# Hybrid GLA/S5 decoder layer on eight cores: first x1 tiles of the FFN fetched on ScalarE's queue, overlays laid out anew, transfers and block 0 reordered

## The diff under test

It does four things. (1) The first four x1 tiles and the gain row for them are fetched by ScalarE's queue (`xfetch`), tile 1 and the gain row into new places over mixer tiles that are free early (`x1rE`, `gpreE`, `fhnE`), and their norms, transposes and copies get other slots. (2) Region R5 is laid out anew; gpre_row is loaded one stage later. (3) The weight conversions are spread over other slots, with none in stage 0, and the loads of xt and xf start later. (4) In block 0 the S5 input products `C` 2 and 3 come earlier on TensorE, and ScalarE's tables (START2) and `kmask` later.

```diff
-    r5 = overlay("R5", [("gpre_row", ..), ("x1r0", ..), ("x1r1", ..), ("fhn0", ..), ("fhn1", ..), ("h2T0", ..)],
+    r5 = overlay("R5", [("h2T0", ..), ("x1r0", ..), ("x1r1", ..), ("fhn0", ..), ("fhn1", ..), ("gpre_row", ..)],
...
     r2 = overlay("R2", [("actT", [NFF, GT], BF16), ("wgB", [8, FH], BF16)], setup,
+                 [("r2pad", [6944], F32), ("fhnE0", [D], BF16), ("fhnE1", [D], BF16), ("gpreE", [D], F32), ("x1rE", [D], F32)],
+    def X1(n):
+        return x1rE if n == 1 else x1r[n % 2]
+    def Fhn(n):
+        return fhnE[n % 2] if n < 4 else fhn[n % 2]
@@ pool_prog: conversions
         def CASTS(i):
-            for ft in range(4):
-                yield (4, 7, 11, 15)[ft]
-                g.wait_ge(*T.at("full", "C", i, ft))
-                convert()
-            if i < LAST:
-                for fh in range(2):
-                    yield (19, 25)[fh]
-                    g.wait_ge(*T.at("full", "u", i + 1, fh))
-                    convert()
-                for ti in range(2):
-                    yield (39, 41)[ti]
-                    g.wait_ge(*T.at("full", "kv", i + 1, ti))
-                    convert()
+            if i == 0:
+                return
+            if i == LAST:
+                yield 4
+                convert()
+                return
+            ... one each at C 2, C 3, u 0, q, k, each F, kv 0, kv 1 (and g 0 in stage 1)
@@ sp_prog: loads of xt and xf
         def NORM(b):
-            yield 2
+            yield 2 if b.idx <= 2 else 13.5
             if b.idx >= 1:
+                if b.idx > 2:
+                    s.wait_ge(*T.at("full", "C", b.idx - 2, 3))
         def BACK(b):
             yield 22
+            if b.idx >= 1 and b.idx + 2 < nb:
+                s.wait_ge(*T.at("full", "u", b.idx + 2, 0))
@@ sp_prog, TAIL
                 wload_ffn("wg", 0, wgs[0], wg_b)
                 wload_ffn("wu", 0, wus[0], wu_b)
-                yield 24
-                s.wait_ge(*T.at("carry", LAST))
-                s.wait_ge(*T.at("full", "C", LAST, 3))
-                s.wait_ge(*T.at("attT", LAST))
-                s.dma_start(out=gpre_row, ...)
-                xload(0)
-                xload(1)
-                yield 37
-                xload(2)
-                xload(3)
                 return
             yield 0
             s.wait_ge(*T.at("Hpb", LAST))
             s.wait_ge(*T.at("mixg", LAST))
+            s.dma_start(out=gpre_row, ...)
+            s.wait_ge(*T.at("ftr", 3))
             wload_ffn("wg", 1, wgs[1], wg_b)
@@ pe_prog
         def MIDS(b):
-                yield (3.5, 3.6, 9, 13)[ft]
+                yield (3.5, 3.6, 5, 8.5)[ft] if b.first else (3.5, 3.6, 9, 13)[ft]
         def TAIL(i):
             if i == LAST:
-                for n in range(2):
-                    yield (40, 42)[n]
+                for n in range(4):
+                    yield (29, 29.1, 37, 37.1)[n]
                     tr(n)
                 return
-            for n in (2, 3):
-                yield (0.5, 0.6)[n - 2]
-                tr(n)
@@ act_prog
         def START2():
-            yield 2
+            yield 9.5
...
-                yield 7
+                yield 13.5
                 kmask(0)
                 kmask(1)
...
+        def xfetch(n):
+            a.wait_ge(*T.at("x1_out", n + 1))
+            a.dma_start(out=X1(n), in_=x1d[n * 128:(n + 1) * 128, :])...
@@ act_prog, TAIL(LAST)
-                for t, what, n in ((32, fnorm, 0), (33, fnorm, 1), (43, evac, 0), (44, evac, 1), (45, fnorm, 2), (46, fnorm, 3)):
+                yield 1
+                a.wait_ge(*T.at("full", "g", LAST, 1))
+                a.wait_ge(*T.at("kend", LAST))
+                a.dma_start(out=gpreE, ...)
+                xfetch(1)
+                a.wait_ge(*T.at("attT", LAST))
+                xfetch(0)
+                yield 18
+                fsquare(0)
+                fsquare(1)
+                yield 26
+                froot(0)
+                froot(1)
+                a.wait_ge(*T.at("carry", LAST))
+                xfetch(3)
+                yield 29
+                evac(0)
+                evac(1)
+                a.wait_ge(*T.at("fhn", 0))
+                xfetch(2)
+                yield 35
+                fnorm(2)
+                fnorm(3)
+                yield 40
+                evac(2)
+                evac(3)
                 return
-            for n in (2, 3):
-                yield (1.5, 1.6)[n - 2]
-                evac(n)
@@ dve_prog, TAIL(LAST)
                 for n in range(4):
-                    yield (35, 36, 47, 48)[n]
+                    yield (27, 27.1, 38.2, 38.3)[n]
                     fhn_(n)
```

More of the change, by code:

```diff
@@ L179, in build_once @@
     win, xt, hns = r1["win"], [r1["xt0"], r1["xt1"]], [r1["hn0"], r1["hn1"]]
[L181 to L184, removed]
+    r5 = overlay("R5", [("h2T0", [8, GT], BF16), ("x1r0", [D], F32), ("x1r1", [D], F32), ("fhn0", [D], BF16), ("fhn1", [D], BF16),
+                        ("gpre_row", [D], F32)],
+                 [("B4", [16, 2, 128], BF16), ("cmask_s", [2, 144], F32), ("cmask_p", [2, BT], F32),
+                  ("attm_s", [128], F32), ("attm_p", [128], F32), ("col1", [NSEQ], F32), ("RT", [16, 65], F32), ("CT", [16, 65], F32),
                   ("ST", [16, 65], F32)])
@@ L213, in build_once @@
     actT = r2["actT"]
+    fhnE, gpreE, x1rE = [r2["fhnE0"], r2["fhnE1"]], r2["gpreE"], r2["x1rE"]
+    def X1(n):
+        return x1rE if n == 1 else x1r[n % 2]
+    def Fhn(n):
+        return fhnE[n % 2] if n < 4 else fhn[n % 2]
     wgs, wus = [r1["wgA"], r2["wgB"]], [r1["wuA"], r3["wuB"]]
@@ L383, in CASTS @@
         def CASTS(i):
-            for ft in range(4):
+            if i == 0:
[4 more added lines that the diff above has]
+                return
+            for ft in (2, 3):
                 yield (4, 7, 11, 15)[ft]
@@ L387, in CASTS @@
                 convert()
-            if i < LAST:
-                for fh in range(2):
-                    yield (19, 25)[fh]
-                    g.wait_ge(*T.at("full", "u", i + 1, fh))
-                    convert()
-                for ti in range(2):
-                    yield (39, 41)[ti]
-                    g.wait_ge(*T.at("full", "kv", i + 1, ti))
-                    convert()
+            yield 19
+            g.wait_ge(*T.at("full", "u", i + 1, 0))
+            convert()
+            for t, nm in ((29.5, "q"), (30, "k")):
+                yield t
+                g.wait_ge(*T.at("full", nm, i + 1))
+                convert()
+            for ti in range(len(blocks[i - 1].otiles)):
+                yield (32, 36)[ti]
+                g.wait_ge(*T.at("full", "F", blocks[i - 1].f0 + ti))
+                convert()
+            for ti in range(2):
+                yield (39, 41)[ti]
+                g.wait_ge(*T.at("full", "kv", i + 1, ti))
+                convert()
+            if i == 1:
+                yield 43
+                g.wait_ge(*T.at("full", "g", 2, 0))
+                convert()
         def MIDG(b):
@@ L518, in TAIL @@
                 wload_ffn("wu", 0, wus[0], wu_b)
-                yield 24
-                s.wait_ge(*T.at("carry", LAST))
-                s.wait_ge(*T.at("full", "C", LAST, 3))
-                s.wait_ge(*T.at("attT", LAST))
-                s.dma_start(out=gpre_row, in_=g_pre_ffn.partition_broadcast(128)).then_inc(
-                    *T.up("dma_gpre", ("gpre_row",), by=16))
-                xload(0)
-                xload(1)
-                yield 37
-                xload(2)
-                xload(3)
                 return
@@ L533, in TAIL @@
             s.wait_ge(*T.at("mixg", LAST))
+            s.dma_start(out=gpre_row, in_=g_pre_ffn.partition_broadcast(128)).then_inc(
+                *T.up("dma_gpre", ("gpre_row",), by=16))
+            s.wait_ge(*T.at("ftr", 3))
             wload_ffn("wg", 1, wgs[1], wg_b)
@@ L907, in tr @@
                     for q in range(4):
-                        ins = mm(bk[:, q * 128:(q + 1) * 128], lhsT=fhn[n % 2][:, (4 * half + q) * 128:(4 * half + q + 1) * 128],
+                        ins = mm(bk[:, q * 128:(q + 1) * 128], lhsT=Fhn(n)[:, (4 * half + q) * 128:(4 * half + q + 1) * 128],
                                  rhs=identb, start=True, stop=True)
@@ L930, in ffn_tr @@
             for q in range(8):
-                ins = mm(bk[:, q * 128:(q + 1) * 128], lhsT=fhn[n % 2][:, q * 128:(q + 1) * 128], rhs=identb,
+                ins = mm(bk[:, q * 128:(q + 1) * 128], lhsT=Fhn(n)[:, q * 128:(q + 1) * 128], rhs=identb,
                          start=True, stop=True)
@@ L1266, in BACK @@
                     *T.up("act_back", ("rsf", f), ("mixer_act",)))
+        def xfetch(n):
+            a.wait_ge(*T.at("x1_out", n + 1))
+            a.dma_start(out=X1(n), in_=x1d[n * 128:(n + 1) * 128, :]).then_inc(*T.up("dma_x1f%d" % (n % 2), ("x1r", n), by=16))
         def fsquare(n):
@@ L1272, in fsquare @@
                 a.wait_ge(*T.at("ftr", n - 2))
```

(20 more changed lines are left out.)

## The program it belongs to

```python
h = rms_norm(x, g_pre_mix); proj = h @ w_in          # q, k, v, g, gk_lr, u
o_gla = gla_chunked(...)                             # 4 heads, chunks of 64
o_gla = rms_norm(o_gla, gla_norm) * silu(g)
y5, h_re, h_im = s5_scan(u, ...)                     # 32 groups x 64 complex states
y5 = gelu(y5); y5 = y5 * sigmoid(y5 @ w_s5_glu); y5 = rms_norm(y5, s5_norm)
mix = concatenate([o_gla, y5]) @ w_o
x = x + rms_norm(mix, g_post_mix)                    # x1
h = rms_norm(x, g_pre_ffn)
f = (silu(h @ w_gate) * (h @ w_up)) @ w_down
x = x + rms_norm(f, g_post_ffn)
```

## The kernel as it stood

| | before |
|---|---|
| time, median (lowest to highest) of 3 runs | 1009.79 us (1008.62 to 1109.59) |
| profiled execution: its own time | 1012.8 us |
| its span, slowest core (all cores) | 1011.3 us (998.5 to 1011.3) |
| granted TensorE clock, mean of each core | 0.938 to 0.947 |
| busy: TensorE, VectorE, ScalarE, GpSimd | 866.2, 522.2, 480.9, 79.0 us |
| the chain that ended last: TensorE, VectorE, ScalarE, issue, DMA | 70%, 11%, 9%, 7%, 2% |

### Its profile

The page is one execution under the profiler, slowest core; times in us unless marked ns, Lnnn a source line. Parts: engine busy times, 40 slices in busy tenths (PEclk is TensorE's granted clock), DMA queues, the critical chain, the costliest instruction groups (busy, mean ns, idle before and its releaser), DMA issues.

```text
span 1011.3 us, 18679 instructions; the slowest of 8 cores (998.5 to 1011.3 us)
## 1 busy us (share of the span) xinstructions
PE 866.2 (86%) x6752; PEld 487.7 (48%) x6752; DVE 522.2 (52%) x885; ACT 480.9 (48%) x852; POOL 79.0 (8%) x149
## 2 busy tenths in 40 slices
PE   0546768887897979885789999999999999999997
PEld 0434555564655656552434444444444444444465
DVE  6766878878987878888323302321032311421123
ACT  5784666757676666645544612442135312321223
POOL 3003111111111111100004000000000000000000
PEclk9977889899988989897899999999999999999999
DMA  8716985471837363366724942210131102200121
GB/s 271 256 53 95 175 147 115 79 169 37 177 66 153 73 139 96 76 168 249 257 113 94 190 119 84 104 63 2 34 109 46 42 1 84 84 1 1 42 84 64
DMA packets 43341, 106.41 MB, mean 105 GB/s; under 512 B 5073, under 2 KB 18530, under 8 KB 42098
## 3 DMA queue, kind: packets, MB, share of 16 engines
q1 hardware_dynamic: 29138, 85.28, 26.3%
q0 software_dynamic: 14112, 19.93, 15.1%
HBM read 102.42 MB, written 34.23 MB: 135 GB/s over the span
## 4 chain that ended last, share of the span: by engine, by line
PE 70%; DVE 11%; ACT 9%; issue 7%; DMA 2%; SPq 0%; DVEq 0%; ACTq 0%
PE bankA L898 15%; PE bankV L898 15%; PE pairW L954 8%; PE pairO L954 8%; PE bankA L639 6%; PE pairO L885 2%; PE bankV L639 2%; PE bankA L652 2%; PE pairW L885 2%; DVE tp L1642 1%; DMA wst<-w_in 1%; PE pairW L855 1%; PE pairW L865 1%; DVE X L1646 1%; PE pairW L849 1%
## 5 line engine op out<-in xcount | busy, mean ns | idle before, releaser
L1736 DVE TENSOR_TENSOR actT<-sgt,bankV 128x512 bf16<-128x512 f32 (+1 forms) x110 | 66.3, 606 | 248.6 <-PE bankV L898 161.3
L1290 ACT ACTIVATE sgt<-bankA 128x512 f32<-128x512 f32 (+1 forms) x110 | 58.6, 533 | 170.1 <-PE bankA L898 160.9
L898 PE MATMUL bankA<-h2T,wgA 128*128 128x512 bf16 (+1 forms) x440 | 91.4, 351 | 4.7 <-ACT sgt L1290 4.7
L639 PE MATMUL bankA<-hT,win 128*128 128x256 bf16 (+3 forms) x648 | 84.1, 291 | 10.0 <-ACT vb L1081 5.5
L898 PE MATMUL bankV<-h2T,wuA 128*128 128x512 bf16 (+1 forms) x440 | 90.0, 347 | 0.2 <-DVE actT L1736 0.2
L898 PE MATMUL bankA<-h2T,wgB 128*128 128x512 bf16 (+1 forms) x440 | 89.9, 347 | 0.0
L898 PE MATMUL bankV<-h2T,wuB 128*128 128x512 bf16 (+1 forms) x440 | 89.9, 347 | 0.0
L639 PEld LDWEIGHTS bankA<-hT,win 128*128 128x128 bf16 (+1 forms) x648 | 64.8, 106 | 24.1 <-issue 12.4
L898 PEld LDWEIGHTS bankA<-h2T,wgA 128*128 128x128 bf16 x440 | 39.8, 98 | 46.2 <-issue 6.6
L898 PEld LDWEIGHTS bankV<-h2T,wuA 128*128 128x128 bf16 x440 | 39.9, 98 | 42.3 <-issue 1.1
L898 PEld LDWEIGHTS bankV<-h2T,wuB 128*128 128x128 bf16 x440 | 39.8, 98 | 41.5
(11 more groups left out here) (308 smaller groups left out, 1484.2 us busy)
## 6 DMA issues: line engine op xcount, KB each, us to landing
x_scratch<-xf SPq DMA_DIRECT2D x17, 512.0 KB, 4.6
x1r<-x_scratch SPq DMA_DIRECT2D x17, 512.0 KB, 5.2
x1o<-x_scratch SPq DMA_DIRECT2D x17, 512.0 KB, 4.5
wst<-w_in SPq DMA_DIRECT2D x8, 1032.0 KB, 8.4
xt<-xp SPq DMA_DIRECT2D x16, 512.0 KB, 7.7
xf<-xp SPq DMA_DIRECT2D x16, 512.0 KB, 11.9
yp<-ot SPq DMA_DIRECT2D x16, 512.0 KB, 3.1
wg_bf<-w_gate POOLq DMA_DIRECT2D x32, 176.0 KB, 10.8
```

What stands on the lines that cost most here:

```text
L639: ins = mm(bk[0:M, o0:o0 + ntb], lhsT=win[:, kt, c0:c0 + M], rhs=hT[:, kt, 0:ntb], start=kt == 0, stop=kt == 7)
L898: ins = mm(bk[:, 0:ng], lhsT=wt[half][:, kt, c0:c0 + 128], rhs=h2T[:, kt, 0:ng], start=kt == 0, stop=kt == 7)
L1290: actv(sgt[ff % 2][:, 0:ng], bank("a", "gate", gi, ff)[:, 0:ng], AF.Silu).then_inc(*T.up("act_ffn", ("free", "gate", gi, ff), ("sgt", gi, ...
L1736: tt(actT[:, ff, 0:ng], sgt[ff % 2][:, 0:ng], bank("v", "up", gi, ff)[:, 0:ng], ALU.mult).then_inc(*T.up("dve_ffn", ("free", "up", gi, ff) ...
```

## Expected

A chain across engines, not TensorE's own work, was taken to bound the kernel where the change acts. Transition 6.4 + block 0 3 + spreading 0.5 = about 10 us, so 1009.8 becomes 1000 us, range 989 to 1009.

## On the chip

The kernel now needs 2.2% less time.

| | before | after |
|---|---|---|
| time, median (lowest to highest) | 1010.5 us (1008.62 to 1109.59) | 990.24 us (988.73 to 990.96) |
| ratio, 95% interval | | 0.9779 (0.976 to 0.9799) |
| profiled execution: its own time | 1012.8 us | 990.47 us |
| span, slowest core (all cores) | 1011.3 us (998.5 to 1011.3) | 988.9 us (983.0 to 988.9) |
| granted TensorE clock, by core | 0.938 to 0.947 | 0.943 to 0.956 |

A forecast was written before the change was run, and what follows sets the result against it.

The forecast's parts named there:

- parts that the forecast had put at 3.5 us: Block 0's reordering, counted at 3 us, and the spreading of the weight conversions, put at 0.5 us.
- the term that was put first: Transition from last mixer stage to FFN: earlier x1 fetch and transposes let the last readout start sooner, 6.4 us less.
- one that was put at 0.5 us: Weight conversions spread over other slots, none moved in block 0: 0.5 us less.
- The step on the spreading: Weight conversions spread, none in block 0: 0.5 us less, an estimate without a row of its own.
- The step on block 0: Block 0: earlier S5 input products, later ScalarE tables; 3 us counted of 7.3 us of waits.
- The discount of 4.3 us: Block 0: only 3 us of the waits' 7.3 us counted, because the state updates behind them stay.
- The step on the transition: End of last mixer stage: readout start at most 7.9 us earlier, less 1.5 us for normalisations and tile 2's fetch: 6.4 us.
- The bound: Transition: the last readout needs pairW free, and VectorE's read of it ends at 480.99 us; at most 7.9 us can go.
- The strongest counter-case: Fetches land 11 us after issue, holding the mixer's chain; later xt/xf loads cost eight stages 3 us each: 1034 us, chance 0.04.

## Afterwards

### Why the direction was right and the size wrong

The forecast was 10 us less, from 1009.8 to 1000 us. Measured were 990.24 us against 1010.5, a ratio of 0.9779: more than twice as much, and mostly from parts that the forecast had put at 3.5 us. That the time lies inside the stated range owes something to luck, as the term that was put first gave little and one that was put at 0.5 us gave most.

**The main cause.** Two parts of the change carry the result, both ahead of the transition. Spreading the weight conversions and loading the mixer's input tiles xt and xf later is worth 10.6 us: with both put back the kernel took 1000.7 us, 0.9884 of the kernel before instead of 0.9779. What they remove are stops of TensorE in the middle of independent matmuls, 7 to 14 us on each core in the mixer before, 0 to 4 us after, 5 to 14 us with both put back. TensorE was out of instructions there, as the traces show. In all 24 stops over 1.5 us of the kernel before an instruction packet of 16 KB arrived inside the stop, and TensorE went on 0.8 to 1.8 us after its end. The stops stand at a few places of TensorE's program, multiples of 256 of its records apart to within one, which is what one packet holds. Where three of them were looked at, data kept the DMA engines full. The stops hit the cores unevenly, and the slowest core sets the time: as a mean of the cores' spans the spreading is worth only 4.4 us (990.3 us with both put back, 985.9 us after). The new order of block 0 is worth 8.2 us: with it undone the kernel took 998.86 us, 0.986 of the kernel before, and stage 0 took 60.2 us instead of 51.9. The two gains and the 2.5 us of the transition add up to 21.3 us of the 22.4 us measured. No run moved the ends of the blocks in the instruction stream itself.

**The step on the spreading failed.** It was put at 0.5 us, "an estimate without a row of its own". The row was there: the chain of waits of the kernel before has pieces named "issue" of 4.80, 3.35 and 3.27 us, 11.4 us together. Measured were 10.6 us. The Trainium skill, "Runtime: NRT & Kernel Launch", section "Instruction fetch mechanics", says that each engine's sequencer streams its instructions by its own DMA queue in blocks of 16 KiB, and that the cost is mostly hidden. The block size agrees with this trace (56 packets, 0.92 MB); hidden it was not in the stops above, 1.5 to 5.2 us each, and here the measurement decides. By the page's "mostly hidden" the spreading would have been worth next to nothing, as forecast.

**The step on block 0 had the right mechanism and too small a size.** The two waits, 3.40 us of TensorE for hT, the transposed input, and 3.87 us of VectorE for an S5 product, were found, and 3 us of the 7.3 were counted, because the state updates behind them stay. The discount of 4.3 us was the error: stage 0 shrank by 7.2 us in the trace of the slowest core (7.9 us as a mean of the eight) and the kernel by 8.2 us. That is about the two waits in full. That they add up in this way was not shown by itself; the update steps behind them started earlier with them.

**The step on the transition failed, and the other way.** It was to give 6.4 us. With the old transition and everything else new the kernel took 992.6 us (0.9804), so the new one is worth 2.5 us (the two intervals just overlap; the traces' means give 2.9 us); from the silu of the last block to the first gate product the kernel after takes 57.7 us, the kernel before 56.8. The bound was found rightly: the readout now starts as soon as the read of its PSUM tile ends, 0.24 us after. What was missed is that this read came later itself: it ended 50.9 us after the last block's silu instead of 41.2 us, and the readout began 51.1 us after it instead of 49.1. ScalarE runs in order, and the squares of the new tiles were put ahead of the mixer's copy of the state; the tiles, issued at 420.11 and 420.64 us, were used only at 437.50, and TensorE waited 10.07 us for the copy. The forecast named this very hold-up, but only as the way to a slower kernel, with a landing time of 11 us and no share in the sum; 1.5 us were taken off. The terms of the sum were also taken as independent, and two of them were not. With the conversions and loads in their old places the new transition took 52.8 us as a mean of the eight cores, 5.0 us less than before and near the forecast. In their new places more conversions run just ahead of the fetch, and it took 57.5 us. With the squares moved behind the copy the kernel took 986.78 us, 0.9743, another 3.6 us less. That the tiles went by another queue did not bring them sooner: 17 us to their use, against 11 us before. The Trainium skill, "DMA: Bandwidth & Descriptors", section "Issuing engines are not separate DMA queues", says that transfers run on the same 16 engines whichever engine issues them, and that another issuer saves only issuing time. The trace agrees: between 420 and 437.5 us the queue with the weight loads (16 of 352 KB) took 63.2% of the 16 engines' time and ScalarE's queue 33.5%, so the two shared full engines.

**The strongest counter-case came true in one half.** The half that did not: later loads of xt and xf were to cost 3 us in each of eight stages. Every stage from 2 on took 43.4 to 43.8 us, where they had taken 43.6 to 48.1. The half that did: the new fetches landed later than 11 us after their issue, and ScalarE, which runs in order, held the mixer's chain.

### What to carry to other kernels

Read idle time that the profile puts down to nothing, inside a run of equal matmuls, as a term of its own: look at the DMA view of just that stretch for an instruction packet, and at what bursts of data surround it. Put the removal of the burst at the sum of those stops in the slowest core's chain, here 11.4 us for the three long ones and 10.6 us measured. Ask too where the burst goes instead: here it went into the stretch of the next fetch and took back 4 to 5 us there. Before a fetched tile is used by an engine that runs in order, ask what stands behind that use, and take the landing time from a stretch with the same traffic, not from a quieter one. In a stage where chains cross between engines, a wait removed at its start may come out in full at its end, even where the later steps are unchanged.

### What the runs showed of the hardware

- TensorE's instructions arrived in packets of 16 KB on a DMA queue of their own (56 packets, 0.92 MB, 255 of TensorE's records in each). In the 10 us ahead of the three long stops of the slowest core the 16 DMA engines were busy for 81% to all of the time, and TensorE stopped for 3 to 5 us in places without any dependency. On the eight cores there were 24 stops over 1.5 us (up to 5.2 us), on the cores whose trace lost no record at places of the program that are multiples of 256 records apart, to within one; with the same bytes moved in a looser order 5 were left.
- Neither kind of traffic did it alone to the same degree: the idle time was 3.0 us (mean of eight cores) with bunched conversions, 4.7 us with bunched loads, 9.3 us with both, 1.9 us with neither.
- A stop costs more than its length: four matmuls took 1.35 us right after one of 3.27 us, 0.75 us ahead of it. The granted clock was 1.00 ahead of the stop, 0.63 in the 4 us behind it (in part at the lower level, 1.2 GHz) and 1.00 again after that. Behind the stop of 4.80 us it was 0.50 for 4 us, the lower level throughout.
- The same two x1 tiles of 512 KB needed 11 to 17 us from issue to use behind or beside the weight loads, against a median of 5.2 us from issue to landing over the kernel before. With the conversions in their new slots it was 16.1 us on SyncE's queue, behind the weight loads, and 17 us on ScalarE's, beside them.
